# Router input from the unscaled residual, token factor in the exponential, overflow list on GpSimd

**Profiler page.** How to read it: one execution, slowest core, us unless ns; L and a number is a source line. 1 busy time by engine, 2 the same in 40 slices (tenths; PEclk the granted TensorE clock), 3 DMA queues, 4 the chain that set the end, 5 groups by cost and what they waited for, 6 DMA issues and landing times.

```text
span 1841.8 us, 26211 instructions
## 1 busy us (share of the span) xinstructions
PE 1780.6 (97%) x9177; PEld 1507.8 (82%) x9177; DVE 1438.3 (78%) x1659; ACT 1161.4 (63%) x1404; POOL 29.0 (2%) x42
## 2 busy tenths in 40 slices
PE   7999999997899999999999999999999989999997
PEld 7988888886788888888888888888888887878986
DVE  7854444786799998999989999999999777626465
ACT  5554344453677778777777777777777546534553
POOL 0000000000000000000000000000000001000000
PEclk9999999997999999999999999999999999989999
DMA  9555555443599999999999999989999633424520
GB/s 332 163 167 202 182 186 194 147 168 128 202 378 380 346 387 330 357 384 345 387 333 349 388 375 358 377 313 382 376 353 383 219 115 128 134 79 153 171 93 35
DMA packets 210541, 482.44 MB, mean 262 GB/s; under 512 B 13269, under 2 KB 14500, under 8 KB 210484
## 3 DMA queue, kind: packets, MB, share of 16 engines
q1 hardware_dynamic: 209840, 480.02, 72.9%
q10 hardware_dynamic: 644, 1.63, 0.3%
HBM read 480.57 MB, written 1.05 MB: 261 GB/s over the span
## 4 chain that ended last, share of the span: by engine, by line
PE 90%; DVE 7%; issue 1%; ACT 1%; DMA 0%; DVEq 0%; POOL 0%; POOLq 0%; ACTq 0%
PE ps L1696 81%; DVE wlo L923 2%; PE ps L1981 1%; DVE arena L914 1%; PE ps L1945 1%; DVE arena L1385 1%; PE ps L2202 1%; ACT whi L422 1%; PE ps L2198 0%; PE ps L1779 0%; PE ps L1992 0%; PE ps L1991 0%; PE ps L2125 0%; PE ps L1835 0%; PE ps L2139 0%
## 5 line engine op out<-in xcount | busy, mean ns | idle before, releaser
L923 DVE TENSOR_TENSOR wlo<-raw,whi 128x1024 fp32r<-128x1024 f32 x910 | 1068.4, 1221 | 271.0 <-ACT whi L422 270.6
L422 ACT ACTIVATE whi<-raw 128x1024 fp32r<-128x1024 f32 x910 | 912.7, 1053 | 468.1 <-PE ps L1696 466.1
L1696 PE MATMUL ps<-whi,ya 128*128 128x512 f32 x2272 | 731.0, 394 | 11.6 <-DVE ya L914 10.3
L1696 PEld LDWEIGHTS ps<-whi,ya 128*128 128x128 f32 x2272 | 429.4, 189 | 101.7 <-issue 7.1
L1696 PE MATMUL ps<-wlo,ya 128*128 128x512 f32 x1136 | 444.6, 391 | 0.0
L1696 PE MATMUL ps<-whi,yh 128*128 128x512 f32 x896 | 285.4, 390 | 0.0
L1696 PEld LDWEIGHTS ps<-wlo,ya 128*128 128x128 f32 x1136 | 215.2, 189 | 43.1
L1696 PEld LDWEIGHTS ps<-whi,yh 128*128 128x128 f32 x896 | 168.2, 188 | 35.6 <-issue 0.7
L1696 PE MATMUL ps<-hhi,whi 128*128 128x256 f32 x656 | 189.0, 288 | 2.5 <-DVE hlo L991 2.2
L1696 PE MATMUL ps<-hlo,whi 128*128 128x256 f32 x656 | 186.3, 284 | 0.0
L1696 PE MATMUL ps<-hhi,wlo 128*128 128x256 f32 x656 | 186.3, 284 | 0.0
(11 more groups left out here) (327 smaller groups left out, 1191.1 us busy)
## 6 DMA issues: line engine op xcount, KB each, us to landing
raw<-in_moe_w_gate SPq DMA_DIRECT2D x112, 1024.0 KB, 5.4
raw<-in_moe_w_up SPq DMA_DIRECT2D x112, 1024.0 KB, 6.3
raw<-in_moe_w_down SPq DMA_DIRECT2D x112, 1024.0 KB, 6.1
raw<-in_even_w_in SPq DMA_DIRECT2D x21, 1024.0 KB, 5.2
raw<-in_w_in SPq DMA_DIRECT2D x20, 1024.0 KB, 6.1
raw<-in_odd_w_in SPq DMA_DIRECT2D x16, 1024.0 KB, 5.3
raw<-in_ffn_w_gate SPq DMA_DIRECT2D x14, 1024.0 KB, 5.2
raw<-in_ffn_w_up SPq DMA_DIRECT2D x14, 1024.0 KB, 5.1
```

The source lines that it names most:

```text
L422: act.activation(hi_of(u)[:, n], raw[:, c % RAW, n], ACT.Copy).then_inc(w_hi, 1)
L923: dve.tensor_tensor(lo_of(u)[:, n], raw[:, c % RAW, n], hi_of(u)[:, n].bitcast(F32), ALU.subtract).then_inc(w_lo, 1)
L1696: ins = pe.matmul(o, s, m, start=first and n == 0, stop=last and n == 2, skip_group_check=True)
```

**Starting point.**

- median of 3 runs: 1842.5 us
- profiled execution, its own time: 1843.81 us
- its span: 1841.8 us
- mean granted TensorE clock: 0.981 of full speed
- TensorE busy: 1780.6 us (97%)
- VectorE busy: 1438.3 us (78%)
- ScalarE busy: 1161.4 us (63%)
- GpSimd busy: 29.0 us (2%), 42 instructions
- chain that ended last: TensorE 90%, VectorE 7%, issue 1%, ScalarE 1%

**Reference program.**

```python
def rms_norm(x, g):
    y = x * lax.rsqrt(jnp.mean(x * x, axis=-1, keepdims=True) + 1e-6)
    return y * g

def moe_swiglu(h, w_router, wg, wu, wd):        # h: 256 x 1024, 8 experts, d_ff 3584
    logits = h @ w_router
    top_v, top_i = lax.top_k(logits, 2)
    gates = jax.nn.softmax(top_v, axis=-1)
    comb = jnp.sum(jax.nn.one_hot(top_i, 8) * gates[..., None], axis=1)
    y = jnp.zeros_like(h)
    for e in range(8):
        y = y + comb[:, e:e + 1] * swiglu(h, wg[e], wu[e], wd[e])
    return y
...
        x = x + hybrid_mixer(rms_norm(x, norm_mix[l]), ...)
        h = rms_norm(x, norm_ffn[l])
        x = x + (swiglu(h, ...) if l == 0 else moe_swiglu(h, ...))
```

**Patch.** The second mixture's last projection now ends as the first one's does: the tokens of tile 0 are transposed inside it and those of tile 1 right behind it, unscaled. The gains are applied while the transposed tokens leave PSUM, and the router's products start column block by column block. The logits therefore lack the token factor, which is positive and leaves their order; it is applied as the scale of the exponential. The token rows are scaled and multiplied by the gain in one instruction each. The first one-hot matrices come straight from the positions, ahead of the gates. The zeroing of the buffers, the triangle of ones and the overflow list are made by GpSimd, and VectorE waits for the list where the second job is placed. The gather's last bank is 7 instead of 0, and the first expert products wait for each half of the gathered tokens apart. Two weight splits that stood ahead of the transposes stand behind the gates. Some semaphores are merged and renumbered.

```diff
@@ gpsimd
+            def overflow():
+                pool.memset(JC, 0.0)
+                pool.wait_ge(sem("r_log"), 1)
+                pool.memset(yh[:, 1536:2048].bitcast(F32), 0.0).then_inc(sem("m_st"), 1)
...
+                pool.wait_ge(sem("r_comb"), 1)
+                G = GT3[:, 0, :].rearrange("p (e f) -> p e f", e=NE)
+                link(pool.tensor_tensor(G, OV.unsqueeze(1).to_broadcast([P, NE, NE]), LTM[:, :].rearrange("p (e f) -> p e f", e=NE), ALU.mult))
+                link(pool.tensor_copy(OVR, G[:, :, 0]))
+                for e in range(1, NE):
+                    link(pool.tensor_tensor(OVR, OVR, G[:, :, e], ALU.add))
+                def total(o, x):
+                    link(pool.tensor_copy(o, x(0)))
+                    for e in range(1, NE):
+                        link(pool.tensor_tensor(o, o, x(e), ALU.add))
+                for m in range(3):
+                    link(pool.tensor_scalar(SEL, OVR, float(m), None, ALU.is_equal))
+                    link(pool.tensor_tensor(SEL, SEL, OV, ALU.mult))
+                    sel2 = SEL.unsqueeze(1).to_broadcast([P, NT, NE])
+                    link(pool.tensor_tensor(EX, T16, sel2, ALU.mult))
+                    total(MX, lambda e: EX[:, :, e])
+                    link(pool.tensor_scalar(POS[:, :, NE + m], MX, -1.0 - P, None, ALU.add))
+                    link(pool.tensor_tensor(EX, COMB[:, :, 0:NE], sel2, ALU.mult))
+                    total(COMB[:, :, NE + m], lambda e: EX[:, :, e])
+                    link(pool.tensor_tensor(T8, SEL, iot[:, 0:NE], ALU.mult))
+                    total(TF[:, m:m + 1], lambda e: T8[:, e:e + 1])
+                pool.tensor_copy(tab[:, 0:4], TF[:, 0:4]).then_inc(sem("r_over"), 1)
...
+                if k == 3:
+                    pool.wait_ge(sem("lru_gate"), 4)
+                    pool.memset(yb[:, 0:2048].bitcast(F32), 0.0)
@@ scalar
-            after(U_LRU1 + 13)
-            load_gain(a["norm_ffn"][1])
-            turn(3, gcol(0, C_NFFN + 8), full=hTf)
-            act.wait_ge(sem("htok"), 1)
-            act.activation(hhi[:, :], HTOK.rearrange("p i n -> p (i n)"), ACT.Copy).then_inc(sem("htok_hi"), 1)
+            for c in (0, 1, 4, 5):
+                act.wait_ge(sem("c_turned"), KD * 2 + (c | 1) + 1)
+                act.activation(hTf[:, c, :], ps[:, c // 2, S * (c % 2):S * (c % 2 + 1)], ACT.Copy, scale=PT[:, 0, C_NFFN + 8 + c:C_NFFN + 9 + c]).then_inc(sem("r_fa"), 1)
+            for i in range(NT):
+                act.wait_ge(sem("htok"), i + 1)
+                act.activation(hhi[:, 1024 * i:1024 * (i + 1)], HTOK[:, i, :], ACT.Copy).then_inc(sem("htok_hi"), 1)
             load_gain(a["norm_final"])
             act.wait_ge(sem("r_sub"), 1)
-            act.activation(ar(256, NT, NE), ar(256, NT, NE), ACT.Exp).then_inc(sem("r_exp"), 1)
+            for i in range(NT):
+                ins = act.activation(EX[:, i, :], EX[:, i, :], ACT.Exp, scale=rst[:, i:i + 1])
+            ins.then_inc(sem("r_exp"), 1)
+            after(U_LRU1 + 13)
@@ vector
-            residual(U_LRU1 + 13)
+            residual_halves(2, U_LRU1 + 13)
+            dve.wait_ge(sem("x_half"), 12)
             ssq_of(3, X[:, 1, :], HTOK[:, 1, :])
-            normed(3, X)
-            after(U_LRU1 + 13)
-            turn(3, gcol(0, C_NFFN + 8), full=hTf)
+            for c in (2, 3, 6, 7):
+                dve.wait_ge(sem("c_turned"), KD * 2 + (c | 1) + 1)
+                dve.tensor_scalar(hTf[:, c, :], ps[:, c // 2, S * (c % 2):S * (c % 2 + 1)], PT[:, 0, C_NFFN + 8 + c:C_NFFN + 9 + c], None,
+                                  ALU.mult).then_inc(sem("r_fv"), 1)
+            def token_rows(i):
+                dve.scalar_tensor_tensor(HTOK[:, i, :], X[:, i, :], rst[:, i:i + 1], BG, ALU.mult, ALU.mult).then_inc(sem("htok"), 1)
             dve.wait_ge(s_bg, 16)
-            for i in range(NT):
-                ins = tt(HTOK[:, i, :], HTOK[:, i, :], BG, ALU.mult)
-            ins.then_inc(sem("htok"), 1)
+            dve.wait_ge(sem("rstd"), 4)
+            token_rows(0)
...
             dve.tensor_scalar(CH, T16, 2.0, None, ALU.is_lt).then_inc(sem("r_ch"), 1)
+            token_rows(1)
...
+            for i in range(NT):
+                for e in range(2):
+                    ins = dve.tensor_scalar(SR[:, i, P * e:P * (e + 1)], iot[:, :], 1.0, T16[:, i, e:e + 1], ALU.add, ALU.is_equal)
+            ins.then_inc(sem("m_s"), 1)
+            for i in range(NT):
+                n = slice(1024 * i, 1024 * (i + 1))
+                dve.wait_ge(sem("htok_hi"), i + 1)
+                tt(hlo[:, n], HTOK[:, i, :], hhi[:, n].bitcast(F32), ALU.subtract).then_inc(sem("htok_lo"), 1)
+            link(dve.tensor_scalar(OV, R[:, 2, :], float(P), None, ALU.is_gt))
...
+            tt(COMB[:, :, 0:NE], EX, MX.unsqueeze(2).to_broadcast([P, NT, NE]), ALU.mult).then_inc(sem("r_comb"), 1)
+            after(U_LRU1 + 13)
...
                 if place is not None:
+                    dve.wait_ge(sem("r_over"), 1)
                     dve.wait_ge(sem("m_str"), place + 1)
@@ tensor
-            turn(3, HTOK)
-            pe.wait_ge(sem("full_a"), 1)
-            pe.wait_ge(sem("full_v"), 1)
+            for k in range(KD):
+                pe.wait_ge(sem("r_fv" if k & 2 else "r_fa"), 2 * (k // 4) + k % 2 + 1)
+                for i in range(NT):
+                    ins = pe.matmul(ps[:, 6 + i, 0:NE], hTf[:, k, P * i:P * (i + 1)], WR[:, k, :], start=k == 0, stop=k == KD - 1)
+            ins.then_inc(sem("r_log"), 1)
...
-            def moe_in(c, d, bank, s):
+            def moe_in(c, d, bank, s, fresh=None):
                 for h in range(2):
                     u = (c + h, d)
+                    if fresh is not None:
+                        pe.wait_ge(sem("m_xlo"), fresh * 2 + h + 1)
```

More of the change, by code:

```diff
@@ L98, in build @@
         RB = sb("RB", [P, S])
+        LTM = sb("ltm", [P, NE * NE])
         tab = sb("tab", [P, 6], I32)
@@ L140, in build @@
         ACS, DEC, EA, NACS = gbv(2720, 32), gbv(2752, 16), gbv(2816, 32), gbv(2976, 32)
+        L, EX = ar(0, NT, NE), ar(256, NT, NE)
+        GT3, EQ3 = ar(512, NT, NE * NE), ar(640, NT, NE * NE)
+        CH, MX, SMX = ar(832, NT, NE), ar(848, NT), ar(852, NT)
+        OV, OVR, SEL = ar(868, NE), ar(876, NE), ar(884, NE)
+        T16, T8 = ar(900, NT, NE), ar(920, NE)
+        POS, COMB = ar(2048, NT, 14), ar(2080, NT, 14)
+        JP, JC = ar(2108, NT, 2), ar(2112, NT)
+        TF = ar(2116, 6)
         w_loaded = [sem(f"w_loaded{i}") for i in range(RAW)]
@@ L163, in build @@
         TB = (0, 0, 0, 0, 4, 4, 4, 0)
-        TURN = {0: 0, 3: 1, 5: 2, 6: 3}
+        TURN = {0: 0, 5: 1, 6: 2}
         PARTS = {0: 0, 5: 1, 6: 2}
@@ L304, in _ @@
             with sp.If(njobs > NE):
+                sp.wait_ge(sem("r_over"), 1)
                 with sp.Fori(NE // 2, npairs) as p:
@@ L365, in _ @@
             pool.memset(tab[:, :], 0).then_inc(s_const, 1)
+            pool.memset(LTM[:, :], 0.0).then_inc(s_const, 1)
+            pool.wait_ge(s_const, 2)
+            for e in range(1, NE):
+                ins = pool.memset(LTM[:, NE * e:NE * e + e], 1.0)
+            ins.then_inc(s_const, 1)
             def rstd(k, n, scale):
@@ L376, in rstd @@
                     pool.tensor_tensor(rst[:, 0:n], tpow[:, 0:n], mhalf[:, 0:n], ALU.pow).then_inc(sem("rstd"), 1)
+            def overflow():
+                pool.memset(JC, 0.0)
+                pool.wait_ge(sem("r_log"), 1)
+                pool.memset(yh[:, 1536:2048].bitcast(F32), 0.0).then_inc(sem("m_st"), 1)
+                pool.wait_ge(sem("m_st"), 1)
+                pool.memset(TF[:, 0:4], 0.0).then_inc(sem("m_ylo"), 1)
+                pool.memset(COMB[:, :, 11:14], 0.0)
+                link(pool.memset(POS[:, :, 11:14], -1.0))
+                pool.wait_ge(sem("r_comb"), 1)
[6 more added lines that the diff above has]
+                    link(pool.tensor_copy(o, x(0)))
+                    for e in range(1, NE):
+                        link(pool.tensor_tensor(o, o, x(e), ALU.add))
[11 more added lines that the diff above has]
+                pool.tensor_copy(tab[:, 0:4], TF[:, 0:4]).then_inc(sem("r_over"), 1)
             SSQ_A = [1, 2, 3, 4, 5, 6, 7, 8, 9, 10]
@@ L398, in _ @@
                     rstd(k, NT, 1.0 / D)
+                if k == 3:
+                    overflow()
         @block.scalar
@@ L453, in load_gain @@
                 act.dma_start(BG, src.partition_broadcast(P)).then_inc(s_bg, 16)
-            X0 = (3, 5, 8)
-            RAW_NORM = {1: 0, 2: 1, 4: 2, 7: 3}
+            X0 = (5, 8)
+            RAW_NORM = {1: 0, 2: 1, 3: 2, 4: 3, 7: 4}
             def turn_raw(n, gain, base=0):
@@ L542, in lru @@
                 act.activation(ya[:, 0:1024], YF[:, 0:4, :], ACT.Copy).then_inc(sem("lru_yhi"), 1)
+                if l == 1:
+                    load_gain(a["norm_ffn"][1])
                 after(c0 + 10, n=3)
@@ L548, in _ @@
                 split((u, 0))
-            act.wait_ge(sem("lam_abs"), 1)
```

(158 more changed lines are left out.)

3 lines of the change are left out of this document (removed).

**Outcome.** New time over old: 0.9955, so close to no change.

| | before | after |
|---|---|---|
| median, 9 runs each | 1842.7 us (1837.56 to 1843.99) | 1833.62 us (1832.41 to 1835.67) |
| span of the profiled execution | 1841.8 us | 1830.4 us |
| GpSimd busy | 29.0 us, 42 instructions | 75.5 us, 156 instructions |

The ratio of the times is 0.9955, 95% interval 0.9946 to 0.9965: 0.45% less. The medians are 9.1 us apart.

The account below looks back on a forecast made before the run. TensorE was taken as the limit before and after the gap ahead of the experts, so the gap's loss is the kernel's. 1842.5 - 15 + 1 (transposes) + 1 (overflow list) gave 1829.5 us, range 1822 to 1838.

Parts of the forecast that it names:

- 1 us for transposes inside the projection: Second mixture's last projection: transposes moved under it were taken to cost 1 us of the gain.
- TensorE bounds both sides of the gap: Between the second mixture's last projection and first expert product, 430.98 to 468.30 us: time lost there should leave the kernel.
- The logits at 437 to 439 us: Router's end: logits come earlier than 448.7 us, with half the transposes under the projection and two weight splits (2.36 us) moved.
- Experts at about 453.5 us: Start of the expert stage: first products at about 453.5 instead of 468.3 us, 15 us less.
- VectorE waits for the list about 27 us into the experts: Expert stage: VectorE needs GpSimd's overflow list, about 100 dependent instructions, about 27 us in; 1 us charged.
- The strongest way to the other side: Expert stage: list hardly advances beside VectorE's splits, TensorE runs out of weights; 25 us lost, 1852 us; slower: 0.08.
- the 14 us that the sum had: Front of the expert stage: 15 us won at the experts' start, less 1 us for transposes inside the projection.

**Why the direction was right and two sizes were wrong.**

The main cause of the outcome: the stretch between the second mixture and the experts became 17 us shorter (the first expert product came at 450.23 us instead of 468.30 us, and 1 us of that lead was there ahead of the changed lines), 2 us more came from the clock, and a new wait then took 8.5 us back. VectorE stood 7.85 us for the overflow list on GpSimd, which held TensorE for 5.72 us and left it at the lower clock for about 5 us. 20.2 us won and 8.5 us lost leave 11.7 us between the traces of the two kernels; their median times differ by 9.1 us (1842.7 and 1833.62 us), since the traced executions, of 1843.81 and 1832.41 us, lie on opposite sides of their medians. With the sums of the list made by halving additions, 50 instructions in all instead of 100, and nothing else changed, the kernel took 1825.17 us and that wait was gone.

The prediction had 15 us won at the experts' start, 1 us for transposes inside the projection and 1 us for the list: 1829.5 us.

- That TensorE bounds both sides of the gap, and that what the gap loses the kernel loses. This held. In every kernel without the wait, from the first scatter product to the last gather product, 946 us passed, whether the first came at 473.9 or at 492.8 us. The DMA share near 1 in this stage was no bound that an earlier start ran into.
- The logits at 437 to 439 us, from 448.7 us. The last product of the router ended at 436.0 us; the direction held and the size was a little small. One reading in it was wrong: not half of the transposes but 4 of 16 run inside the projection, 12 behind it. With the transposes put back behind the scaling, the kernel with the halved list took 1829.03 us instead of 1825.17 us, and its experts started 4.5 us later.
- Experts at about 453.5 us, 15 us earlier. They came at 450.23 us, 18.1 us earlier (17 without the lead from ahead of the changed lines): 14.2 us behind the router's last product, which ended at 436.0 us. And they came at full clock: in the kernel before, TensorE had idled 4.73 us ahead of them and their first products ran at the lower level up to 472.7 us. Here it idled 0.56 us. That adds 2 us, so that the lead at the first scatter product was 20.2 us. The term left the clock out.
- "VectorE waits for the list about 27 us into the experts. I charge 1 us." This is the step that failed; the mechanism was named, and its term was 8.5 us. The point of need was put too early: VectorE came for the list at 489.5 us, 39 us into the experts, and the trace of before had it at 41 us (509.68 us). That error hid a part of the loss: at 27 us 47 of the list's 100 instructions had yet to start, an estimated wait of 13 us at the spacing of 0.27 us that they had while VectorE stood. The term failed by the pace, for the list was far slower than hoped: 51.3 us for its 100 instructions, against 28 us at the quiet spacing of 0.28 us. The row of 1.03 us for a small GpSimd instruction stood in the trace of before, and VectorE was in a weight split there (from 106.36 us, the GpSimd instruction from 106.61 us). Beside the splits each addition took 1.16 us, and VectorE was busy for 15.2 of the 20 us from 450 and for 19.1 of the 20 us from 470, mostly with splits.
- The strongest way to the other side was this same wait, at 25 us. It came at a third of that, because the list did advance beside VectorE: one instruction in 1.16 us beside the splits, and one in 0.27 us while VectorE waited or ran an instruction that reads PSUM. When VectorE came for it, 72 of its 100 instructions had started; the other 28 took 7.6 us at the quiet rate.

The 1 us for transposes inside the projection was about right: the product behind them began 0.93 us after the one ahead of them (429.12 and 428.19 us), where neighbours begin 0.23 us apart, so they cost 0.7 us, and the 20.2 us are what was left with it. So the front won 6 us more than the 14 us that the sum had, and the list lost 7.5 us more than its 1 us. That the total came within 4.1 us of the forecast is luck, as the two misses nearly cancel. The range would have held either of them alone (about 1823 and 1837 us), so that the total lay in it says little of the steps.

Moving the list from VectorE to GpSimd was no gain in the form it had. With the list alone put back on VectorE the kernel took 1831.41 us (1825.02 to 1833.22), no more than the 1833.62 us with it on GpSimd, and the last gather product began at 1426.0 us against 1427.1 us: VectorE's 6.2 us ahead of the experts cost about what the wait later cost. With the first expert products waiting for both halves of the gathered tokens, and the halved list, the kernel took 1822.45 us (1822.35 to 1826.51); what that part of the change is worth stays open, and so does the share of the zeroing on GpSimd and of the gates behind the one-hot matrices, which were not tried alone. The transposition and the list together account for about 12 us of the first scatter product's lead of 20.2 us (4.5 and 7.4 us by the runs' traces), and 1 us lay ahead of the changed lines; how the rest divides is not shown.

The Trainium skill bears on the list's pace. Its page "SBUF — State Buffer" says in the section "Who interferes with whom" that a VectorE tensor_tensor with both inputs in SBUF contends with GpSimd's reads. In the section "SBUF: two separate sides" it says that of the two the one that starts first holds the shared ports for its whole instruction and the other is blocked. The trace agrees for GpSimd: 1.16 us an addition beside splits of 1.22 us, 0.27 us without them, also while VectorE was busy with an instruction that takes one of its two large inputs from PSUM (seven additions in 1.87 us at 477.25 us). For VectorE the trace shows no price: its splits took 1221 ns beside the list and without it.

**What to carry to other kernels.**

Work moved to an idle engine still has a point at which someone needs it; work out when that point comes in the kernel after the change, and how fast the work runs beside what the neighbouring engine does there (here 1.16 us an instruction instead of 0.27). A chain of dependent small instructions costs by their number: halving pairs instead of running sums cut it from 51 to 30 us and took 8.45 us off the median. When a lead is won at one place and missing at the end, compare the starts of like instructions in the two traces along the way: the stretch where the difference shrinks holds the new wait.

**What the hardware showed.**

- A GpSimd instruction on 1 to 16 elements a partition took as long as VectorE's split beside it: seven of them in a row ran at 1.16 us each, and at 0.27 us each once VectorE stood still or ran an instruction with one input in PSUM. A busy VectorE alone did not slow them. The splits weren't slowed (1221 ns in both cases).
- A wait cost TensorE more than its length. After 5.72 us of idle time the granted clock was 0.55 to 0.60 until 505.5 us, about 2.5 us more. Ahead of the experts an idle time of 0.56 us left it at 1.00, where 4.73 us in the kernel before had left 0.51 (its stretch from 466 to 470 us). An idle time of 2.59 us, in the kernel whose first products waited for both halves, was enough: 0.51 from 455.8 to 459 us.
- The clock's changes don't fall at the same instruction in each kernel. The last 24 products of the router took 2.85 us in the kernel after and 3.96 us in the one with the halved list, and the stages from the last gather to the last attention transpose took between 369.1 and 375.2 us with the same instructions. So a difference of a few us between two whole executions doesn't show what an edit at the front did; the starts of like instructions near the edit show it better.
